# Two-layer attention network on one core: outputs of six tiles per attention stage copied out of PSUM once and split by GpSimd

### What does this kernel compute?

```python
for i in range(DEPTH):
    if i % 2 == 0:
        a = nsa_mixer(x, ...)       # out @ w_o at its end
    else:
        a = moba_mixer(x, ...)      # out @ w_o at its end
    x = layer_norm(ALPHA * x + a, ln1_g[i], ln1_b[i])
    f = swiglu(x, ffn_wg[i], ffn_wu[i], ffn_wd[i])
    x = layer_norm(ALPHA * x + f, ln2_g[i], ln2_b[i])
```

### Which lines change?

For tiles 0 to 5 of both stages the bank is read once: by ScalarE for even tiles, by VectorE for odd ones, into one of two SBUF buffers in `x_cols_raw`. GpSimd makes `a_hi` from the buffer and then `a_lo`, one tile after the other; a buffer is written again only when its low part is done. TensorE waits for the copy instead of the low part before it reuses a bank. Tiles 6 and 7 are done as before, and the low part of tile 6 also waits for GpSimd's last one.

```diff
--- before.py
+++ after.py
@@ -167,6 +167,8 @@
         w1_in = sem("w1_in")
         gain_in = sem("gain_in")
         consts = sem("consts")
+        out_copied = sem("out_copied")
+        split_hi = sem("split_hi")
         a_hi_ready = sem("a_hi_ready")
         a_lo_ready = sem("a_lo_ready")
         wg_hi_ready = sem("wg_hi_ready")
@@ -261,6 +263,18 @@
         MOBA = dict(jobs=MOBA_JOBS, job=moba_job, j0=NSA_JOBS, a0=A_N1, u=U_WO1)
 
 
+
+        COPIED = 6
+
+        def copies_before(j0):
+
+            return COPIED if j0 > 0 else 0
+
+        def high_parts(a):
+
+            return a - COPIED * ((a >= A_O0) + (a >= A_O1))
+
+
         MOBA_BANKS = [0, 2, 0, 2, 6, 6]
 
         CHUNK_BANKS = ((3, 1), (0, 3))
@@ -315,6 +329,8 @@
         def s_bank(b, h):
 
             return 2 * (1 - b) + h
+
+        out_rows = x_cols_raw[:, 0, 0:512].rearrange("p (b h r) -> p b h r", b=2, h=HALF)
 
         def out_ps(t):
 
@@ -454,17 +470,27 @@
                     if l == 3 and half == 0:
                         finish_first_half()
 
+            def split_outputs(j0):
+                for t in range(COPIED):
+                    gp.wait_ge(out_copied, copies_before(j0) + t + 1)
+                    nc.gpsimd.tensor_copy(a_hi[:, :, t, :], out_rows[:, t % 2]).then_inc(split_hi, 1)
+                    gp.wait_ge(split_hi, copies_before(j0) + t + 1)
+                    nc.gpsimd.tensor_tensor(a_lo[:, :, t, :], out_rows[:, t % 2], a_hi[:, :, t, :].bitcast(f32),
+                                            ALU.subtract).then_inc(a_lo_ready, 1)
+
             def rows_done(sets):
                 gp.wait_ge(turned, sets)
 
             rows_done(KS + 1)
             load_gain(0)
+            split_outputs(0)
             roots(0)
             gp.wait_ge(x_ready, 4)
             load_gain(1)
             roots(1)
             rows_done(MK1 + 1)
             load_gain(2)
+            split_outputs(NSA_JOBS)
             roots(2)
             gp.wait_ge(x_ready, 12)
             load_gain(3)
@@ -615,9 +641,18 @@
                     last.then_inc(p_ready, 1)
 
                 def outputs_hi(i):
+                    t = job(i)[0]
+                    if t < COPIED and t % 2 == 1:
+                        return
                     act.wait_ge(pv_done, j0 + i + 1)
-                    t = job(i)[0]
-                    copy(a_hi[:, :, t, :], out_ps(t)).then_inc(a_hi_ready, 1)
+                    if t >= COPIED:
+                        copy(a_hi[:, :, t, :], out_ps(t)).then_inc(a_hi_ready, 1)
+                        return
+                    if t >= 2:
+                        act.wait_ge(a_lo_ready, a0 + t - 1)
+                    if t >= 1:
+                        act.wait_ge(out_copied, copies_before(j0) + t)
+                    copy(out_rows[:, t % 2], out_ps(t)).then_inc(out_copied, 1)
 
                 exp(0)
                 if j0 == 0:
@@ -965,7 +1000,17 @@
 
                 def outputs_lo(i):
                     t = job(i)[0]
-                    dve.wait_ge(a_hi_ready, a0 + t + 1)
+                    if t < COPIED and t % 2 == 0:
+                        return
+                    if t < COPIED:
+                        dve.wait_ge(pv_done, j0 + i + 1)
+                        if t >= 2:
+                            dve.wait_ge(a_lo_ready, a0 + t - 1)
+                        dve.wait_ge(out_copied, copies_before(j0) + t)
+                        nc.vector.tensor_copy(out_rows[:, t % 2], out_ps(t)).then_inc(out_copied, 1)
+                        return
+                    dve.wait_ge(a_lo_ready, a0 + t)
+                    dve.wait_ge(a_hi_ready, high_parts(a0) + t - COPIED + 1)
                     minus(a_lo[:, :, t, :], out_ps(t), a_hi[:, :, t, :].bitcast(f32)).then_inc(a_lo_ready, 1)
 
                 row_maxima(0)
@@ -1039,7 +1084,7 @@
                                                        gain[:, 1, at], ALU.mult, ALU.add).then_inc(x_ready, 1)
 
                 def columns_lo(half, part):
-                    dve.wait_ge(a_hi_ready, a0 + 2 * half + part + 1)
+                    dve.wait_ge(a_hi_ready, high_parts(a0) + 2 * half + part + 1)
                     minus(a_lo[:, half, 4 * part:4 * part + 4, :],
                           ps[:, TURN_BANK[l][2 * half + part], :].rearrange("p (k r) -> p k r", k=4),
                           a_hi[:, half, 4 * part:4 * part + 4, :].bitcast(f32)).then_inc(a_lo_ready, 1)
@@ -1396,7 +1441,7 @@
                 b = i % 2
                 pe.wait_ge(pT_ready, j0 + i + 1)
                 if t >= 2 and first:
-                    pe.wait_ge(a_lo_ready, a0 + t - 1)
+                    pe.wait_ge(out_copied, copies_before(j0) + t - 1)
                 dst = ps[:, 6 + t % 2, 0:S]
                 if j0 == 0 and first:
                     for h in range(2):
```

### Where does the old version spend its time?

The page is one execution under the profiler, slowest core; times in us unless marked ns, Lnnn a source line. Parts: engine busy times, 40 slices in busy tenths (PEclk is TensorE's granted clock), DMA queues, the critical chain, the costliest instruction groups (busy, mean ns, idle before and its releaser), DMA issues.

```text
span 638.9 us, 11267 instructions
## 1 busy us (share of the span) xinstructions
PE 626.5 (98%) x4675; PEld 545.5 (85%) x4675; DVE 397.5 (62%) x512; ACT 310.6 (49%) x442; POOL 23.1 (4%) x68
## 2 busy tenths in 40 slices
PE   9999999999999999999999999999999999999995
PEld 6877766788899999999878888768889999999984
DVE  5894699867754444444688664877674454444446
ACT  6582599833534433334444355774354433344420
POOL 5000000001000000000000000000100000000002
PEclk9999999999999999999999999999999999999998
DMA  8993420126555555555534653322575545555501
GB/s 307 421 359 124 161 105 2 52 105 241 203 217 183 192 196 198 198 199 198 197 133 155 245 193 132 132 96 103 198 269 209 189 188 181 181 179 192 194 1 66
DMA packets 18878, 113.30 MB, mean 177 GB/s; under 512 B 2832, under 2 KB 3344, under 8 KB 6288
## 3 DMA queue, kind: packets, MB, share of 16 engines
q1 hardware_dynamic: 16672, 102.65, 44.1%
q10 hardware_dynamic: 1008, 5.77, 2.3%
q0 software_dynamic: 1152, 4.19, 2.0%
HBM read 111.56 MB, written 1.05 MB: 176 GB/s over the span
## 4 chain that ended last, share of the span: by engine, by line
PE 91%; DVE 5%; ACT 2%; issue 1%; DVEq 0%; ACTq 0%
PE ps L1499 28%; PE ps L1511 14%; PE ps L1147 12%; PE ps L1149 12%; PE ps L1148 12%; PE ps L1239 2%; PE ps L1371 2%; ACT arena L611 2%; DVE arena L959 1%; DVE neg_max L943 1%; PE ps L1229 1%; PE ps L1311 1%; PE ps L1182 1%; PE ps L1190 1%; PE ps L1235 1%
## 5 line engine op out<-in xcount | busy, mean ns | idle before, releaser
L768 DVE TENSOR_TENSOR w_lo<-raw,w_hi 128x2048 fp32r<-128x2048 f32 (+2 forms) x102 | 220.3, 2167 | 154.8 <-ACT w_hi L479 154.3
L479 ACT ACTIVATE w_hi<-raw 128x2048 fp32r<-128x2048 f32 (+2 forms) x102 | 184.8, 1818 | 166.1 <-PE ps L1499 115.6
L1147 PE MATMUL ps<-w_hi,a_hi 128*128 128x512 f32 x308 | 122.5, 398 | 0.6 <-DVE a_lo L768 0.6
L1149 PE MATMUL ps<-w_hi,a_lo 128*128 128x512 f32 x308 | 120.1, 390 | 0.0
L1148 PE MATMUL ps<-w_lo,a_hi 128*128 128x512 f32 x308 | 120.0, 390 | 0.0
L1499 PE MATMUL ps<-w_hi,a_hi 64*128 64x512 f32 x512 | 111.9, 392 | 0.0
L1499 PE MATMUL ps<-w_hi,a_lo 64*128 64x512 f32 x512 | 110.5, 387 | 0.0
L1499 PE MATMUL ps<-w_lo,a_hi 64*128 64x512 f32 x512 | 110.3, 386 | 0.0
L1147 PEld LDWEIGHTS ps<-w_hi,a_hi 128*128 128x128 f32 x308 | 57.8, 188 | 14.2 <-issue 1.7
L1149 PEld LDWEIGHTS ps<-w_hi,a_lo 128*128 128x128 f32 x308 | 57.8, 188 | 12.3
L1148 PEld LDWEIGHTS ps<-w_lo,a_hi 128*128 128x128 f32 x308 | 57.9, 188 | 11.2
(11 more groups left out here) (187 smaller groups left out, 645.9 us busy)
## 6 DMA issues: line engine op xcount, KB each, us to landing
raw<-stream SPq DMA_DIRECT2D x93, 1024.0 KB, 4.8
arena<-w ACTq DMA_DIRECT2D x4, 1024.0 KB, 13.5
rows<-norms POOLq DMA_DIRECT2D x8, 512.0 KB, 4.6
raw<-stream SPq DMA_DIRECT2D x4, 512.0 KB, 8.1
x_cols_raw<-x_cols SPq DMA_DIRECT2D x4, 256.0 KB, 6.0
x<-x_rows ACTq DMA_DIRECT2D x1, 1024.0 KB, 4.8
out<-x SPq DMA_DIRECT2D x3, 256.0 KB, 2.0
raw<-stream ACTq DMA_DIRECT2D x2, 256.0 KB, 5.0
```

The costliest lines, as they stand in the source:

```text
L479: return nc.scalar.activation(dst, src, ACT.Copy, scale=scale)
L768: return nc.vector.tensor_tensor(dst, a, b, ALU.subtract)
L1147: nc.tensor.matmul(dst, hi, m_hi, start=start, stop=False)
L1149: return nc.tensor.matmul(dst, lo, m_hi, start=False, stop=stop)
```

### How long did it take before?

| What | Value |
|---|---|
| time, median of 3 runs | 641.02 us (640.89 to 641.52) |
| the profiled execution | 640.61 us, span 638.9 us |
| PE (TensorE) busy | 626.5 us, 98% |
| DVE (VectorE) busy | 397.5 us, 62% |
| ACT (ScalarE) busy | 310.6 us, 49% |
| POOL (GpSimd) busy | 23.1 us, 4% |
| chain that ended last | PE 91%, DVE 5%, ACT 2% |
| first attention stage, 81.0 to 118.8 us | PE 35.32, DVE 34.64, ACT 36.12, POOL 0.00 us busy |
| second attention stage, 406.9 to 421.0 us | PE 13.56, DVE 12.08, ACT 14.10, POOL 0.00 us busy |

### What was predicted before the run?

It took the scores-maxima-scaling-turn loop to pace the first stage and gapless VectorE the second. Terms of +0.9, +0.4 and +0.6 us made 641.0 + 1.9 = 642.9; it predicted 642.8 us, range 639.8 to 645.2.

### Faster or slower?

Change in run time: +0.14%.

641.87 us (median of 22 runs, 641.49 to 642.6) against 641.02 us before: 1.0014 times the time before, 95% interval 1.0008 to 1.0019. That is 0.85 us slower, 0.13%, on the forecast side and less than half of the 1.9 us that were added up. The profiled execution took 641.89 us.

What follows compares the result with a forecast made beforehand.

Steps and rivals of the forecast that it cites:

- the 1.9 us that were added up: Whole kernel: +0.9 us second stage, +0.4 us first stage, +0.6 us second stage's end, on top of 641.0 us.
- the band of 0.2%: Whole kernel: time within 0.2% of the time before, chance 0.35; slower by more 0.48, faster by more 0.17.
- The two engines hold each other up: Even tiles, both stages: GpSimd's passes exclude VectorE's fast-mode scaling, one pass of 0.64 us per tile; opposite case 640.0 us.
- First stage, +0.4 us forecast: First attention stage, even tiles: VectorE's idle gap takes most of a 0.64 us hold-up, leaving 3 x 0.15 us.
- the gap: First attention stage: VectorE idles 0.35 us before the row maxima until TensorE's scores arrive.
- the assumed 0.64: GpSimd's pass over 128x256: 0.64 us, estimated from an addition over 128x512 that took 1278 ns.
- Second stage's scaling, +0.9 us net forecast: Second attention stage, even tiles: scaling held up one 0.64 us pass, less the 0.34 us low part removed, three times.
- End of the stage, +0.6 us forecast: Second stage's end: tile 5's passes meet the 2.29 us weight subtraction; tile 6's low part, which TensorE needs, waits: +0.6 us.
- The gain that was named, 1.0 us at most: Second attention stage, VectorE: even tiles 0, 2 and 4 lose low parts of 0.34 us each, at most 1.0 us.

### Why was the prediction right in direction and too large?

**The main cause.** The 0.85 us were lost in the second attention stage, because GpSimd's passes over SBUF and VectorE's instructions that read SBUF hold each other up. It happens in two places. At the end, GpSimd's cast of tile 5 lasted 2.54 us in place of 0.40 behind VectorE's 2.29 us weight subtraction, and tile 6's low part, which starts TensorE's last products, waited 1.10 us for GpSimd. In the jobs, VectorE's scaling of even tiles took 1.6 to 1.8 us in place of 1.0, so that TensorE's own work came late too. With tile 5 taken from GpSimd alone the kernel took 641.56 us, with the even tiles' passes moved behind the scaling alone 641.85, with both 641.07, and the kernel before 641.0. With all waits and copies kept but GpSimd's passes cut to eight of 256 elements it took 640.68 us: the passes are the whole loss.

**Direction and size.** The measured 0.13% lies within the band of 0.2%, which the prediction gave a chance of 0.35; more, 0.48, stood on a larger loss. The stated range, 639.8 to 645.2 us, reaches to both sides of the time before, so it tests the mechanism little.

**The two engines hold each other up: right.** The prediction took it from the scaling's fast mode (348 ns for 256 elements, 284 for 128) and from the Trainium skill; no row before the change showed it. The trace after shows it both ways: VectorE's scaling grew from 1.01 to 1.62 us beside two passes, and GpSimd's cast from 0.40 to 2.54 us. With passes cut to eight elements the cast behind the subtraction still took 2.18 us against 0.24 for one of its kind earlier, so it waited for the instruction and not for a share of bandwidth. The Trainium skill, "SBUF — State Buffer", section "Who interferes with whom", has both cases: a VectorE instruction in a two-port mode, and one with two SBUF inputs against a GpSimd instruction that reads SBUF, with the later one blocked for the whole of the earlier. The trace agrees for the weight subtraction, which has two SBUF inputs, with these 2.18 us.

**First stage, +0.4 us forecast: 0.** The scaling grew there too, from 1.25 to 1.66 us, but VectorE's low part of 0.42 us, which had left, made room for it, and the two traces were 0.26 us apart before the stage and at its end. The prediction said that the gap takes most of it; it took all, since only 0.41 us of the assumed 0.64 came.

**Second stage's scaling, +0.9 us net forecast (three passes of 0.64 us less three low parts of 0.34): right per tile, but nothing on the path that ended last.** Each even tile's scaling grew by 0.57 to 0.75 us, near the assumed pass of 0.64. Counted from the stage's first row maxima, TensorE weighed the values of the last job 0.99 us later than before (22.62 against 21.63). It had waited 0.58 us for tile 6's low part before, though, and it waited 0.61 us for it after, so its own delay did not count as long as that low part was late too. On the way to that low part, the weight subtraction before the last one started no later than before (17.47 against 17.53 us): the stretch had eaten what the work taken off VectorE and ScalarE gave, since with passes of eight elements it started at 16.98. With tile 5 taken from GpSimd, tile 6's low part waited for GpSimd no more and TensorE's own lateness set the end, 0.56 us above the kernel before, with an interval that just reaches none; a delay of TensorE by tile 3's low part is in it.

**End of the stage, +0.6 us forecast: 1.02 us in the trace.** That is how much later tile 6's low part started (23.54 against 22.52 us from the stage's first maxima), while the weight subtraction in front of it started 0.16 us earlier. The term was right in kind, in place and in the waiter, and too small; the prediction did not say from what it took 0.6. The run with the even tiles' passes moved (641.85) does not price it alone: there the weight subtraction before the last one started 0.46 us earlier and then lost 0.45 us to tile 4's moved pass.

**The sum was the step that failed.** It added the delay in the jobs and the delay at the end, 0.9 and 0.6 us, as if each moved the last products. In the trace the first made TensorE 0.99 us late and the second made the low part 1.02 us late that TensorE waits for. These run at the same time and TensorE starts at the later one, so the second stage lost 1.03 us in the trace, 0.85 in the medians, and not 1.5; with 0.4 us for the first stage, which did not come, the sum reached 1.9. The two paths are not apart all the way: the scaling also decides when the weight subtractions start (16.98 us behind the stage's first maxima with the short passes, 17.47 with the full ones), so that a loss equal to the larger of two separate prices is not shown.

**The gain that was named, 1.0 us at most: about 0.3.** With GpSimd's passes cut to eight of 256 elements the kernel took 640.68 us, 0.32 less than before, within the uncertainty of no gain. VectorE then has gaps of 0.25 and 0.16 us before the even tiles' maxima, where it had none: part of what left it went into a wait for TensorE's scores.

### What carries over to other kernels?

Before work goes to an idle engine, ask what it shares with the busy ones: here a pass of GpSimd over SBUF stood behind one long VectorE instruction for 2.2 us even when it was eight elements long, and whoever waited for the pass waited for that instruction. Look at the last tile before a stage ends, where the handed-over work has no slack, and keep it on the old way. Two delays that end in the same wait are not simply added: follow each to the instruction that waits, and remove both before judging either. And look in the trace of an experiment whether it moved the collision elsewhere: passes moved off the scaling here lengthened a weight subtraction by 0.45 us, and the time stood still.

### What did the runs show of the hardware?

GpSimd's passes over 128x256 elements of fp32 took 0.40 us for the cast and 0.73 us for the subtraction with nothing beside them, and 0.19 and 0.20 us over 128x8. The profile shows a hold-up as length of the instruction held up (the cast's 2.54 us, of which 0.40 are its own), not as idle time before it, so it has to be sought in the lengths. VectorE's row maxima, which read PSUM, took 1.01 to 1.02 us with or without a GpSimd pass beside them. The hold-up goes both ways: in the run in which the even tiles' passes start behind the scaling, a weight subtraction that started 0.14 us after GpSimd's subtraction took 2.74 us in place of 2.29.
